# First weights loaded ahead of the second modulation block, and a lead of two column blocks

## What was changed

In SyncE's order the load of unit 0's weights moves ahead of the load of the second column block of `w_ada`. In ScalarE's order the three spread copies come ahead of rounding the first weights, and in the loop a row block's bias, rounding and the next copy of columns follow one another for the same k; unit 1's weights are rounded ahead of row block 1. COLS_AHEAD goes from 3 to 2, so the product of row block k follows the modulation of column block k + 2. VectorE makes the low part of a row block right after its `h_pre`, not one row block later.

```diff
--- before.py
+++ after.py
@@ -106,7 +106,7 @@
 ADA = MROUNDS * KD
 
 ADA_AFTER = {1: 4, 2: 4, 3: 3, 4: 3, 5: 2}
-COLS_AHEAD = 3
+COLS_AHEAD = 2
 
 
 TAPS = {"ga": (19, 18, 9), "u": (4, 4), "v": (7, 7, 2), "gc": (5, 5, 2), "gb": (5, 5, CK + 1)}
@@ -635,8 +635,8 @@
             sp.dma_start(taprow[:], conf_w.rearrange("l a n -> (l a n)").rearrange("(c p) -> c p", p=P)
                           ).then_inc(vec_loaded, 16)
             load_ada(0)
+            load_w(0)
             load_ada(1)
-            load_w(0)
             load_ada(2)
             load_ada(3)
             load_w(1)
@@ -1000,21 +1000,21 @@
             nc.scalar.activation(dc[:, 0:POOL_C, 256:376], chunk_of(m)[:, 0:POOL_C, 256:376], ACT.Copy
                                  ).then_inc(st_copied, 1)
             cols_to_rows(0)
-            high_of(0)
             spread_copy(1, CHUNK_AT["norm1"], 0)
             act.wait_ge(tps_read, 3)
             cols_bias(0)
             spread_copy(1, CHUNK_AT["norm1"], 1)
             spread_copy(1, CHUNK_AT["norm1"], 2)
+            high_of(0)
+            h_high(0)
             cols_to_rows(1)
-            for k in range(KD):
-                if k + 1 < KD:
-                    cols_bias(k + 1)
-                h_high(k)
-                if k + 2 < KD:
-                    cols_to_rows(k + 2)
+            for k in range(1, KD):
+                cols_bias(k)
                 if k == 1:
                     high_of(1)
+                h_high(k)
+                if k + 1 < KD:
+                    cols_to_rows(k + 1)
 
             def ya_high(c):
                 n = CHUNK_AT[("ya", c)]
@@ -1485,9 +1485,7 @@
                 if k == 0:
                     dve.wait_ge(rstd_ready, NT)
                 h_pre(k)
-                if k:
-                    h_low(k - 1)
-            h_low(KD - 1)
+                h_low(k)
```

## The computation

```python
c_act = jax.nn.silu(c)
mod = (c_act @ w_ada[l] + b_ada[l])[:, None, :]
sh1, sc1, g1, sh2, sc2, g2 = jnp.split(mod, N_MOD, axis=-1)
h = rmsnorm(x, norm1_g[l]) * (1 + sc1) + sh1
...
z = h @ w_in
u, gb, gc, v, ga, gg = jnp.split(z, IN_SPLITS, axis=-1)
```

## The kernel as it stood

| | |
|---|---|
| median of three runs | 1060.99 us (1059.69 to 1061.45) |
| profiled execution | 1060.77 us, span 1059.0 us |
| mean granted TensorE clock | 0.985 |
| busy: TensorE / weight load / VectorE / ScalarE / GpSimd | 97% / 94% / 78% / 41% / 21% |
| granted clock 33 to 40 us, 40 to 60 us | 0.50, 0.96 |
| DMA read and written | 110.40 MB, 37.44 MB |

### One profiled run, no edit

The page is one execution under the profiler, slowest core; times in us unless marked ns, Lnnn a source line. Parts: engine busy times, 40 slices in busy tenths (PEclk is TensorE's granted clock), DMA queues, the critical chain, the costliest instruction groups (busy, mean ns, idle before and its releaser), DMA issues.

```text
span 1059.0 us, 19253 instructions
## 1 busy us (share of the span) xinstructions
PE 1024.9 (97%) x7811; PEld 995.9 (94%) x7811; DVE 830.2 (78%) x1213; ACT 434.4 (41%) x637; POOL 226.3 (21%) x225
## 2 busy tenths in 40 slices
PE   6899999999999799999999999999999999999996
PEld 5587899999999799999999999999999999999996
DVE  5677799984577877876777677699988988988866
ACT  6431222212346456545545555464333343342221
POOL 3720000000001200000000000045554554554500
PEclk8899999999999999999999999999999999999999
DMA  9979833432345622644444534587545535325212
GB/s 282 320 235 358 243 80 83 97 93 63 76 92 153 166 80 90 204 152 138 155 140 131 175 112 153 168 264 225 167 130 170 147 117 182 102 82 219 81 57 105
DMA packets 118242, 161.21 MB, mean 152 GB/s; under 512 B 6945, under 2 KB 80104, under 8 KB 116089
## 3 DMA queue, kind: packets, MB, share of 16 engines
q1 hardware_dynamic: 112263, 146.25, 43.1%
q0 software_dynamic: 5808, 13.17, 6.8%
q10 hardware_dynamic: 82, 0.55, 0.2%
HBM read 110.40 MB, written 37.44 MB: 140 GB/s over the span
## 4 chain that ended last, share of the span: by engine, by line
PE 86%; DVE 6%; DMA 3%; SPq 2%; issue 2%; ACT 1%; POOL 0%; DVEq 0%
PE banks L2471 30%; PE banks L2579 24%; PE banks L2213 23%; PE banks L2619 3%; PE banks L2233 2%; DMA plain<-in_w_ada 1%; SPq L617 1%; PE banks L2361 1%; DVE split L2005 1%; DMA plain<-in_w_in 1%; PE banks L2339 1%; PE banks L2651 1%; DMA plain<-in_w_ff 1%; DVE xT L2049 0%; DVE xT L2052 0%
## 5 line engine op out<-in xcount | busy, mean ns | idle before, releaser
L2471 PE MATMUL banks<-split 128*128 128x262 f32 x2688 | 333.1, 286 | 6.2 <-DVE xT L1590 5.2
L2471 PEld LDWEIGHTS banks<-split 128*128 128x128 f32 x2688 | 330.9, 191 | 8.2 <-DVE xT L1590 5.4
L2579 PE MATMUL banks<-split 128*128 128x258 f32 x2352 | 283.2, 283 | 3.3 <-DVE xT L2049 1.6
L2579 PEld LDWEIGHTS banks<-split 128*128 128x128 f32 x2352 | 282.5, 189 | 3.8 <-issue 2.1
L2213 PEld LDWEIGHTS banks<-split 128*128 128x128 f32 x1629 | 256.8, 188 | 6.5 <-issue 3.4
L2213 PE MATMUL banks<-split 128*128 128x344 f32 x1629 | 261.1, 321 | 1.4 <-POOL split L841 1.1
L906 POOL TENSOR_TENSOR split<-plain,split 128x512 fp32r<-128x512 f32 x98 | 148.9, 1544 | 460.1 <-ACT split L1148 460.1
L1148 ACT ACTIVATE split<-plain 128x1024 fp32r<-128x1024 f32 (+1 forms) x120 | 112.5, 949 | 179.4 <-PE banks L2579 138.3
L2052 DVE TENSOR_TENSOR xT<-xT,banks 128x516 f32<-128x516 f32 x180 | 123.2, 686 | 28.2 <-PE banks L2579 23.4
L1530 DVE SCALAR_TENSOR_TENSOR plain<-plain 128x1023 f32<-128x1023 f32 (+14 forms) x90 | 114.2, 1269 | 2.9
L2005 DVE TENSOR_TENSOR split<-plain,split 128x524 fp32r<-128x524 f32 x106 | 96.7, 917 | 1.9 <-ACT split L1239 1.7
(11 more groups left out here) (245 smaller groups left out, 804.8 us busy)
## 6 DMA issues: line engine op xcount, KB each, us to landing
plain<-hid_home SPq DMA_DIRECT2D x106, 262.0 KB, 3.6
hid_home<-xT SPq DMA_DIRECT2D x102, 262.0 KB, 3.3
plain<-in_w_ff SPq DMA_DIRECT2D x18, 1024.0 KB, 6.5
plain<-in_w_ada SPq DMA_DIRECT2D x16, 1024.0 KB, 7.9
plain<-in_w_ff SPq DMA_DIRECT2D x56, 256.0 KB, 3.8
plain<-in_w_in SPq DMA_DIRECT2D x17, 512.0 KB, 4.2
plain<-in_w_ada SPq DMA_DIRECT2D x16, 512.0 KB, 7.0
split<-plain POOLq DMA_DIRECT2D x15, 512.0 KB, 4.6
```

Source lines behind the costliest of these rows:

```text
L2471: last = nc.tensor.matmul(banks[:, bank + t, 0:width], weight(p, w, i), operand(p, x, pieces[n], t, width), start=(p in FIRST_OF_CHAIN and ...
L2579: last = nc.tensor.matmul(banks[:, bank + t, 0:QT], weight(p, h, 2 * kb + jj), halves(queue_piece(e, x))[:, t, 0:QT], start=(p in FIRST_OF ...
```

## Measured

About level: a run takes 0.40% more time than it did.

| | before | after |
|---|---|---|
| median | 1059.83 us (1059.18 to 1061.45, 6 runs) | 1064.69 us (1062.97 to 1065.89, 6 runs) |
| profiled execution, span | 1060.77 us, 1059.0 us | 1064.39 us, 1062.5 us |
| mean granted clock | 0.985 | 0.985 |

The change makes the kernel slower: ratio 1.0040, 95% interval 1.0028 to 1.0052, some 4 to 5 us.

A forecast was written before the change was run, and what follows sets the result against it. TensorE, busy 97% of the span, bounds the kernel. Late start 0.8 plus 1.4 owed minus 2.8 gives 0.6 us gain; a 1.1 us wait or 1.4 of low clock makes 0.5-2 us loss: 1062.2 us, range 1059.6 to 1064.6.

The forecast's parts named there:

- The first product starts 4 to 5 us earlier.: At the kernel's start, weights loaded earlier, spread copies ahead and a lead of two bring TensorE's first product from 39.01 to 34-35 us.
- ScalarE waits for the second weights until 37.15 us, and column block 2 is transposed at 39.8.: After the first product, ScalarE waits until 37.15, rounds weights (1.06) and row 1 (1.15), copies (0.38); TensorE transposes at 39.8.
- The start loses 0.5 us at the full clock, where the copy's new place costs 1.1 us once, or 2 us at the low clock.: Through the first two products: 0.6 us to the good, then a 1.1 us wait or some 1.4 more; 0.5 to 2 lost.
- the two ways: First two products: full clock with a TensorE wait of about 1.1 us, or low clock costing the pair some 1.4 more.
- the late start: TensorE's transposition of column block 2 at 39.8 us, against the kernel before's first product at 39.01: 0.8 us.
- Behind the start TensorE runs without a break, so the loss neither shrinks nor grows.: After the first products TensorE hardly waits, so nothing later gives back the 0.5 to 2 us lost at the start.
- The shift passes to the end.: From the start to the kernel's end, the 0.5 to 2 us loss stays, as TensorE runs without a break.
- a wait of one step: In the step after the second product, at the full clock, TensorE waits about 1.1 us for the copy behind its row's rounding.

## Looking back

### Why the forecast had the direction and not the size

The main cause of the slowdown: in the changed kernel ScalarE copies the next block of modulation columns only after it has rounded the current row block, while before the copy came first. ScalarE goes through its instructions in order, so TensorE's next transposition and modulation wait for the whole chain of the row block before (bias, gain, product, rounding), and at first for the second weights too, whose rounding also came to stand ahead of the copy. With that copy alone put back ahead of both, the changed kernel's time over the kernel before fell from a ratio of 1.0040 (1.0028 to 1.0052) to 1.0016 (1.0002 to 1.0031); in a variant with the lead and the second weights undone as well, moving the copy ahead brought it from 1.0040 (1.0025 to 1.0056) to 1.0008 (0.9998 to 1.0018).

The prediction was 1062.2 us, 1.2 over the 1060.99 then known for the kernel before, with a range of 1059.6 to 1064.6. The measured time was 1064.69, 0.1 above that range's upper end, with a ratio worth 4.2 us. The forecast gave 0.58 to a change within 0.2% and 0.30 to a slower kernel, and the slower one came. The profiled executions lose 3.6 us up to the first later modulation and nothing behind it: 2.3 us while the first two row blocks are multiplied, and 1.3 us from there on. Point by point:

- *The first product starts 4 to 5 us earlier.* It started 2.9 us earlier (36.06 against 38.94 us), last held by GpSimd's sample columns. As forecast, the wait behind it used the gain up: the next transposition came at 40.34 us.
- *ScalarE waits for the second weights until 37.15 us, and column block 2 is transposed at 39.8.* The mechanism is in the trace (37.92 and 40.34 us, the load having landed 0.8 us later). But it was not the cause by itself: with these weights rounded later, everything else as changed, the kernel still took 1.0055 (1.0037 to 1.0074) of the time before. The copy still stood behind a rounding there, and the transposition of column block 3 waited 0.73 us for it.
- *The start loses 0.5 us at the full clock, where the copy's new place costs 1.1 us once, or 2 us at the low clock.* The trace took the low-clock way and lost 2.3 us: the same work was done at 47.13 us, before at 44.81. Column block 2 was transposed 1.33 us behind the 39.01 us at which the kernel before had begun its first product, where the forecast had 0.8, and the transposition and modulation that were owed took 2.85 us, as in the forecast's low clock (1.4 and 1.4 more). So this term came out at its upper end and a little over, while the point forecast, 1.2 us, lay between the two ways. The forecast laid the late start on the load of the second weights. The runs show that it hangs on the copy's place: with the copy alone put back ahead, column block 2 was transposed right behind the first product, at 38.87 us, and the same work was done at 44.2 us, in the trace of that variant.
- *Behind the start TensorE runs without a break, so the loss neither shrinks nor grows.* That step failed: 1.3 us were added. With a lead of two the last row block's product follows its transposition after only 18 matmuls, and its row is not ready: two waits, 0.51 and 0.39 us, 0.9 of the 1.3, which no variant with a lead of three shows. The forecast put this at nothing. With the lead alone put back to three the loss did not grow any more behind the start (3.7 us at the third row block's product, 49.83 against 46.11, and 3.7 at the first later modulation), but the start lost more, and the ratio was 1.0059 (1.0037 to 1.0081). How much of the time hangs on the lead alone is not settled: with the copy ahead, a lead of two (1.0016) and a lead of three (1.0008, with the second weights late as well) lie within each other's intervals.
- *The shift passes to the end.* Right: from the first later modulation to the MLP's first product it is 291.2 us in both kernels.

The forecast weighed the two visible moves, the lead and the second weights, and undoing both left the loss whole at 1.0040 (1.0025 to 1.0056). The third move, one copy that changed places with one rounding, was in the sum only as a wait of one step.

The low clock is a part of the loss in this execution. It was 0.50 (1.2 GHz) from 36 us on in both kernels; before, it was back at 1.00 (2.4 GHz) in the stretch from 42 to 44 us, after, it was still 0.50 there, behind a stretch (38 to 40 us) in which TensorE was busy for only 1.01 of 2 us. That the waits keep it low is not shown. In the variant with a lead of three, late second weights and the copy ahead, TensorE was busy for 4.00 of 4 us from 36 to 40 us and the clock was 0.50 until 44 us; and with the second weights late alone it was back as early as before, yet the first later modulation came 2.8 us late. The Trainium skill, "TensorE: Matmul & The Clock Gate", section "What's actually happening", says that "the default state is throttled, and activity releases the throttle". The traces agree in part: in each kernel here the clock rose in a stretch in which TensorE was busy, but being busy did not always raise it soon. The windows of the kernel after (stretch us, its length, TensorE busy with its matmuls, granted clock, DMA share, GB/s):

```profile
38.00:40.00 2.00, 1.01 (x4) 0.50 1.12 298
40.00:42.00 2.00, 1.66 (x12) 0.50 1.13 287
42.00:44.00 2.00, 2.00 (x15) 0.50 1.16 307
44.00:46.00 2.00, 1.85 (x12) 0.94 1.13 337
```

### What to carry to other kernels

On an engine that works in order, an instruction that frees another engine goes ahead of one that needs the longer chain; of two neighbours in a loop, ask which one the bottleneck engine waits for. Before shortening a lead, read the time from a block's first input to its last output (here from transposition to low part, 63.4 to 68.4 us for the last block) and look at the last turn of the loop, where nothing is left to fill it. A diff with several moves is best priced by undoing each alone and by putting in the harmless part alone: here undoing the two conspicuous moves, the lead and the place of the second weights, gave nothing back.

### What the runs showed of the hardware

A short VectorE instruction waited for a long GpSimd one. L1479 (128x9) takes 0.23 us as a rule, but with GpSimd making the low part of the second weights (L841), in the variant with a lead of three and these weights late, it took 1.91 us and ended with GpSimd's instruction, at 40.3 us (timeline):

```profile
37.89 2.35 POOL L841 TENSOR_TENSOR split<-plain,split 128x1024 fp32r<-128x1024 f32 x1
...
38.36 1.91 DVE L1479 TENSOR_SCALAR plain<-modT,vecT 128x9 f32<-128x9 f32 x1 [0.49 <-ACT modT L992]
```

The kernel before shows it too: there L1479 began at 31.41 us, took 1.82 us and ended at 33.23, beside GpSimd's L841 from 30.86 to 33.20. In the kernel after L1471 is lengthened beside GpSimd's L841, to 2.36 us from 1.28 to 1.29 in later blocks; it ended 1.1 us behind that instruction (42.48 against 41.40), and it is a link of the chain of waits, from 40.12 us on. The Trainium skill, "SBUF — State Buffer", section "Who interferes with whom", describes a port pair of VectorE and GpSimd that one instruction holds to its end while the other blocks; the two ends at 40.3 us agree with that, and no run here tells the ports from another reason.
